# Hybrid decoder trunk: sample states in four portions among blocks 0 to 3, and smaller, fewer loads at the start

## The diff under test

- The sample generator starts in block 0 and gives out 6, 10, 10 and 6 pairs of states after the scans of blocks 0, 1, 2 and 3.
- The first weight chunk (`v0` of layer 0) is loaded as two transfers of 256 columns, and its first readers in layer 0 wait for each half by itself.
- The reset mask `rst` is written by three memsets instead of a load. The gate weights are laid out on the host: `w_glr` and `w_gk2` come in one load each.
- The load of `vecs`, and `nbg` that is made of it, move from the setup to the third tile, with the other constants.
- The first chunk of each scan leaves out the product with the zero state.
- The last tile's final norm adds up its squares, scales and stores by halves.
- The scheduler's model counts two bytes an element, not four, for sources that are bf16.

```diff
+        if n == 0:
+            for i in range(2):
+                c = slice(256 * i, 256 * i + 256)
+                plq.dma(vs[0][:, :, c], todo[0][1][:, :, c], writes=[first[i]])
+            views[order[n][0]] = [b] + vs
+            return
...
     def setup():
         spq.dma(ident.t[:, :], ident_d[:, :], writes=[ident])
-        spq.dma(vec_t.t[:, :], vecs[:, :], writes=[vec_t])
         vcopy(ident_bf.t[:, :], ident.t[:, :], [ident], [ident_bf])
...
+        memset(rst.t[:, :], 1.0, [rst])
+        memset(rst.t[:, 0:128:LS], 0.0, [rst])
+        memset(rst.t[:, 128::128], 0.0, [rst])
+
+    def rest_consts():
+        spq.dma(vec_t.t[:, :], vecs[:, :], writes=[vec_t])
         ts(nbg.t[:, :], vec_t.t[:, V_BGK:V_BGK + 8], -1.0, ALU.mult, [vec_t], [nbg])
-
-    def rest_consts():
-        plq.dma(rst.t[:, :], rst_d[:, :], writes=[rst])
...
     def gla_consts(l):
-        plq.dma(wglr.t[:, :, 0:16], w_in_chunk(l, C_GLR, 16), writes=[wglr])
-        for j in range(4):
-            plq.dma(wgk2.t[32 * j:32 * j + 16, :], w_gk2[l], writes=[wgk2q[j]])
+        plq.dma(wglr.t[:, :, 0:16], w_glr[l], writes=[wglr])
+        plq.dma(wgk2.t[:, :], w_gk2[l], writes=[wgk2])
...
+    def last_half(t, hf):
+        hs = [hB[t].t[:, i * 512:(i + 1) * 512] for i in range(2)]
+        s0, s1 = ssq[0], ssq[1]
+        act(fj.t[:, hf * 512:(hf + 1) * 512], hs[hf], AF.Square, [hH[t][hf]], [fj, ssq[hf]], accum=ssq[hf].t[:, 0:1])
...
+        for i in range(2):
+            stt(hs[i], hs[i], s1.t[:, 0:1], wn.t[:, i * 512:(i + 1) * 512], ALU.mult, ALU.mult, [hH[t][i], s1, wn], [hH[t][i]])
+            spq.dma(dst[:, i * 512:(i + 1) * 512], hs[i], reads=[hH[t][i]])
...
+            if l == 0 and hf == 0:
+                ps = psum()
+                for i in range(2):
+                    c = slice(256 * i, 256 * i + 256)
+                    pe_group([(ps.t[:, c], hn_v(b)[:, kt, j * 128:(j + 1) * 128], view[:, kt, c], kt == 0, kt == KT - 1, True)
+                              for kt in range(KT)], [first[i], hnB[BLK[b][0] + j]], [ps])
...
-                if n % 8 == 7 and n < 31:
+                if n in (5, 15, 25):
                     yield
...
+        if t == 2:
             rest_consts()
...
                 samples = gla_sample(l)
-            else:
-                next(samples, None)
+            next(samples, None)
```

More of the change, by code:

```diff
@@ L164, in build_program @@
     w_in = din("w_in", [DEPTH, D, IN_COLS])
-    w_gk2 = din("w_gk2", [DEPTH, 16, 512])
+    w_gk2 = din("w_gk2", [DEPTH, 128, 512])
+    w_glr = din("w_glr", [DEPTH, 128, KT, 16])
     w_pmT = din("w_pmT", [DEPTH, 4, 128, 128])
@@ L177, in build_program @@
     cmask = din("cmask", [128, 2, 128])
-    rst_d = din("rst", [128, 640])
     ident_d = din("ident", [128, 128])
@@ L381, in fn @@
                 release((sem, 16 * self.cnt[k]), rs, ws)
-            n = 4
+            n = 4 if in_.dtype == F32 else 2
             for s in in_.shape:
@@ L497, in build_program @@
     wgk2 = sbc("wgk2_bf", [128, 512], BF16)
-    wgk2q = [B(wgk2.t) for _ in range(4)]
     wpm = sbc("wpm_bf", [128, 4, 128], BF16)
@@ L540, in build_program @@
     slot_cnt = [0] * NSLOT
+    first = [B(), B()]
     hkb = {0: 0, 1: 4, 2: 93, 3: 97, 4: 61, 5: 65, 6: 69, 7: 73, 8: 8, 9: 12, 10: 16, 11: 20, 12: 77, 13: 81, 14: 85, 15: 89, 16: 45}
@@ L667, in fn @@
             release((slot_sem[k], 16 * slot_cnt[k]), rs, ws)
-        record(POOL, fn, (), [b], 900.0 * len(todo), 0.0, byts=byts)
+        record(POOL, fn, (), [b] + (first if n == NSLOT else []), 900.0 * len(todo), 0.0, byts=byts)
         views[order[n][0]] = [b] + vs
@@ L680, in setup @@
         spq.dma(ident.t[:, :], ident_d[:, :], writes=[ident])
-        spq.dma(vec_t.t[:, :], vecs[:, :], writes=[vec_t])
         vcopy(ident_bf.t[:, :], ident.t[:, :], [ident], [ident_bf])
+        memset(ssq[7].t[:, :], 1.0, [ssq[7]])
+        act(ssq[7].t[:, :], ssq[7].t[:, :], AF.Ln, [ssq[7]], [ssq[7]])
         memset(wglr.t[:, :, :], 0.0, [wglr])
-        memset(wgk2.t[:, :], 0.0, wgk2q)
         memset(bsp.t[:, :, :], 0.0, [bsp])
@@ L762, in norm_final @@
         spq.dma(rows(y_p, y_s, t), src, reads=srcB)
+    def last_half(t, hf):
+        hs = [hB[t].t[:, i * 512:(i + 1) * 512] for i in range(2)]
+        s0, s1 = ssq[0], ssq[1]
+        act(fj.t[:, hf * 512:(hf + 1) * 512], hs[hf], AF.Square, [hH[t][hf]], [fj, ssq[hf]], accum=ssq[hf].t[:, 0:1])
+        if hf == 0:
+            op(DVE, lambda: nc.vector.tensor_scalar(out=s0.t[:, 0:1], in0=s0.t[:, 0:1], scalar1=1.0 / D, scalar2=EPS, op0=ALU.mult, op1=ALU.add),
+               [s0], [s0], 90.0, 90.0)
+            return
+        act(s1.t[:, 0:1], s1.t[:, 0:1], AF.Ln, [s1, s0], [s1], bias=s0.t[:, 0:1], scale=1.0 / D)
+        act(s1.t[:, 0:1], s1.t[:, 0:1], AF.Exp, [s1], [s1], scale=-0.5)
+        dst = rows(y_p, y_s, t)
+        for i in range(2):
+            stt(hs[i], hs[i], s1.t[:, 0:1], wn.t[:, i * 512:(i + 1) * 512], ALU.mult, ALU.mult, [hH[t][i], s1, wn], [hH[t][i]])
+            spq.dma(dst[:, i * 512:(i + 1) * 512], hs[i], reads=[hH[t][i]])
     def rows(src_p, src_s, t):
@@ L782, in gate @@
             ps = psum()
-            pe_group([(ps.t[:, 0:T], wgk2.t[:, h * 128:(h + 1) * 128], glr.t[:, 0:T], True, True)], [glr] + wgk2q, [ps])
+            pe_group([(ps.t[:, 0:T], wgk2.t[:, h * 128:(h + 1) * 128], glr.t[:, 0:T], True, True)], [glr, wgk2], [ps])
             x = lv[h % 2]
@@ L814, in vgrp @@
             s, view = wget(l, "v%d" % hf)
-            ps = proj_tm(s, view, b, j)
+            if l == 0 and hf == 0:
[4 more added lines that the diff above has]
+                              for kt in range(KT)], [first[i], hnB[BLK[b][0] + j]], [ps])
+            else:
+                ps = proj_tm(s, view, b, j)
             if b == 0 and j == 0:
@@ L889, in gla_scan @@
                         e0 = h * 256 + hf * 128
-                        mms.append((osl, v_t[par][:, j, e0:e0 + 128], a.t[:, h, :], True, False, True))
-                        mms.append((osl, Sb[h].t[:, hf * 128:(hf + 1) * 128], kq[:, 0, h, sl], False, True, True))
-                pe_group(mms, [vj[par][j], a] + Sb[2 * h2:2 * h2 + 2] + qB, [ps])
+                        begin = t0 + j == 0
+                        mms.append((osl, v_t[par][:, j, e0:e0 + 128], a.t[:, h, :], True, begin, True))
+                        if not begin:
+                            mms.append((osl, Sb[h].t[:, hf * 128:(hf + 1) * 128], kq[:, 0, h, sl], False, True, True))
+                pe_group(mms, [vj[par][j], a] + (Sb[2 * h2:2 * h2 + 2] + qB if t0 + j else []), [ps])
                 p2 = psum(RECUR)
@@ L1123, in ff2 @@
                 add_half(t, hf, ps)
+                if sl == 3 and l + 1 == DEPTH and t == NTILE - 1:
+                    last_half(t, hf)
+            if sl == 3 and l + 1 == DEPTH and t == NTILE - 1:
+                continue
             if sl == 3:
@@ L1147, in build_program @@
             memset(U[h].t[:, :], 0.0, [U[h]], E=POOL)
-            memset(Sb[h].t[:, :], 0.0, [Sb[h]], E=POOL)
         for b in range(NB):
@@ L1201, in _consts @@
         invc[:, g, :] = 1.0 / np.minimum(w, np.arange(16) + 1)
[L1202 to L1205, removed]
+    return cm, ident, mcol, invc
 def kernel(x_prompt, x_sample, state_gla, state_pool, norm_mix, w_in, w_gk2, b_gk, gla_norm,
@@ L1221 @@
         vecs[:, V_PSC + l * 4:V_PSC + (l + 1) * 4] = f(pool_scale)[l].reshape(4, 128).T
-    cm, ident, mcol, invc, rst = _consts()
+    cm, ident, mcol, invc = _consts()
+    gk2 = np.zeros((DEPTH, 4, 32, 512), np.float32)
+    gk2[:, :, 0:16, :] = f(w_gk2)[:, None]
+    gk2 = gk2.reshape(DEPTH, 128, 512)
+    glr = np.ascontiguousarray(f(w_in)[:, :, C_GLR:C_GLR + 16].reshape(DEPTH, KT, 128, 16).transpose(0, 2, 1, 3))
     w8 = np.swapaxes(f(w_spatial)[:, :, 0:8, 0:8], 2, 3).transpose(0, 2, 1, 3).reshape(DEPTH, 8, 32)
@@ L1225 @@
     shared = {
-        "w_in": f(w_in), "w_gk2": f(w_gk2), "w_pmT": np.ascontiguousarray(np.swapaxes(f(w_pool_mix), 2, 3)),
+        "w_in": f(w_in), "w_gk2": gk2, "w_glr": glr, "w_pmT": np.ascontiguousarray(np.swapaxes(f(w_pool_mix), 2, 3)),
         "w_spT": np.ascontiguousarray(np.swapaxes(f(w_spatial), 2, 3)), "b_spatial": f(b_spatial),
@@ L1229 @@
         "w_ff1": f(w_ff1), "w_ff2": f(w_ff2), "nrows": nrows, "vecs": vecs, "cmask": cm, "ident": ident,
-        "w8rep": rep, "mcol": mcol, "invc": invc, "rst": rst,
+        "w8rep": rep, "mcol": mcol, "invc": invc,
     }
```

## What the kernel has to compute

```python
def mixer_block(h, ...):
    hn = rms_norm(h, norm_mix)
    q, k, v, g_out, g_lr, xp, u, vv, gates = split(hn @ w_in)
    g_log = log_sigmoid(g_lr @ w_gk2 + b_gk) / 16
    o, s_new = gla_mix(q, k, v, g_log, s_gla, chunk)   # S = diag(a) S + k^T v ; o = q S
    branch_a = (rms_norm(o, gla_norm) * silu(g_out)) @ w_br_a
    branch_b = pool_mix(xp, hist) @ w_br_b
    branch_c = spatial_gate(gelu(u), gelu(vv)) @ w_br_c
    merged = sigmoid(ga) * branch_a + sigmoid(gb) * branch_b + sigmoid(gc) * branch_c
    return h + merged @ w_out, s_new, ...

def ffn_block(h, ...):
    a = relu(rms_norm(h, norm_ffn) @ w_ff1)
    return h + (a * a) @ w_ff2
```

## Where the time went without the edit

| what | before |
|---|---|
| median of 3 runs | 2431.46 us (2429.0 to 2438.96) |
| the profiled execution, its time | 2434.85 us |
| span of the profiled core | 2433.8 us (cores 2411.9 to 2433.8) |
| TensorE (PE) busy | 2358.3 us, 97% |
| VectorE (DVE) busy | 1283.2 us, 53% |
| ScalarE (ACT) busy | 874.5 us, 36% |
| GpSimd (POOL) busy | 125.7 us, 5% |
| share of the chain that ended last | PE 91%, DMA 4%, ACT 2%, issue 2%, DVE 2% |

### One profiled run, no edit

How to read it: one execution, slowest core, us unless ns; L and a number is a source line. 1 busy time by engine, 2 the same in 40 slices (tenths; PEclk the granted TensorE clock), 3 DMA queues, 4 the chain that set the end, 5 groups by cost and what they waited for, 6 DMA issues and landing times.

```text
span 2433.8 us, 40722 instructions; the slowest of 8 cores (2411.9 to 2433.8 us)
## 1 busy us (share of the span) xinstructions
PE 2358.3 (97%) x13546; PEld 1239.4 (51%) x13546; DVE 1283.2 (53%) x2266; ACT 874.5 (36%) x1795; POOL 125.7 (5%) x181
## 2 busy tenths in 40 slices
PE   5899899999999999999999998999999999999998
PEld 3555455545445454545555545555554554545453
DVE  4777585444456444434656766744443754434455
ACT  4877553222233111212357576422222321111133
POOL 2001100000000000000000111000000000000000
PEclk9999999999999999999999999999999999999999
DMA  9534956245183040506271357451724522222112
GB/s 170 146 101 98 185 190 124 83 79 123 70 156 53 1 70 1 70 1 105 82 137 49 110 112 174 146 128 65 139 83 85 115 44 35 36 35 36 18 61 87
DMA packets 176579, 219.21 MB, mean 90 GB/s; under 512 B 13786, under 2 KB 160730, under 8 KB 173272
## 3 DMA queue, kind: packets, MB, share of 16 engines
q0 software_dynamic: 82224, 78.49, 23.4%
q1 hardware_dynamic: 94152, 138.12, 17.7%
HBM read 240.48 MB, written 55.05 MB: 121 GB/s over the span
## 4 chain that ended last, share of the span: by engine, by line
PE 91%; DMA 4%; ACT 2%; issue 2%; DVE 2%; DVEq 0%; POOL 0%; ACTq 0%; SPq 0%; POOLq 0%
PE ps L452 90%; PE ps L465 1%; DMA gla_s<-Sf 1%; DMA Sf<-sgla 1%; DMA wring<-w_in 1%; ACT L415 1%; DMA xt<-xp 1%; ACT rsg L415 0%; DVE xn L426 0%; DVE hx L426 0%; DVE tmp L426 0%; ACT Sb L415 0%; ACT go L415 0%; ACT xj L415 0%; DVE hn L435 0%
## 5 line engine op out<-in xcount | busy, mean ns | idle before, releaser
L452 PE MATMUL ps<-hn,wring 128*128 128x384 bf16 (+1 forms) x6400 | 1249.8, 348 | 0.0
L452 PEld LDWEIGHTS ps<-hn,wring 128*128 128x128 bf16 x6400 | 622.5, 98 | 534.0 <-issue 4.5
L452 PE MATMUL ps<-wring,a 128*128 128x512 bf16 x2176 | 477.5, 379 | 0.2 <-DVE a L423 0.2
L415 ACT ACTIVATE rl<-ps 128x384 f32<-128x384 f32 (+1 forms) x320 | 170.7, 534 | 644.4 <-PE ps L452 534.6
L423 DVE TENSOR_TENSOR h<-h,ps 128x512 f32<-128x512 f32 x340 | 233.0, 687 | 257.9 <-PE ps L452 256.3
L423 DVE TENSOR_TENSOR a<-rl 128x384 bf16<-128x384 f32 (+1 forms) x320 | 195.6, 612 | 277.5 <-ACT rl L415 272.6
L452 PEld LDWEIGHTS ps<-wring,a 128*128 128x128 bf16 x2176 | 212.6, 98 | 253.2 <-issue 0.7
L415 ACT ACTIVATE sg<-ps 128x384 f32<-128x384 f32 (+1 forms) x240 | 128.1, 534 | 445.3 <-PE ps L452 318.9
L452 PE MATMUL ps<-wring,hn 128*128 128x512 bf16 x816 | 190.2, 382 | 10.4 <-DMA wring<-w_in 8.2
L423 DVE TENSOR_TENSOR tmp<-sg,ps 128x384 f32<-128x384 f32 (+1 forms) x160 | 97.2, 608 | 155.3 <-ACT sg L415 78.8
L452 PE MATMUL ps<-OBs,wring 128*128 128x384 bf16 (+1 forms) x640 | 143.8, 347 | 0.0
(11 more groups left out here) (140 smaller groups left out, 1763.6 us busy)
## 6 DMA issues: line engine op xcount, KB each, us to landing
wring<-w_ff POOLq DMA_DIRECT2D x32, 1024.0 KB, 14.4
wring<-w_in POOLq DMA_DIRECT2D x30, 1024.0 KB, 17.5
Sf<-sgla SPq DMA_DIRECT2D x64, 256.0 KB, 4.5
gla_s<-Sf SPq DMA_DIRECT2D x64, 256.0 KB, 3.9
H4s<-H_d SPq DMA_DIRECT2D x12, 768.0 KB, 7.3
OBs<-OB_d SPq DMA_DIRECT2D x12, 768.0 KB, 5.2
h_d<-h SPq DMA_DIRECT2D x17, 512.0 KB, 3.2
h<-h_d SPq DMA_DIRECT2D x17, 512.0 KB, 10.1
```

The costliest lines, as they stand in the source:

```text
L415: op(ACT, lambda: nc.scalar.activation(out=now(out), in_=now(in_), func=func, **kw), reads, writes, occ, 125.0, SETS.get(func))
L452: inst = nc.tensor.matmul(now(m[0]), m[1], m[2], start=m[3], stop=m[4], **kw)
```

## Forecast, written ahead of the run

TensorE, busy 97% of the span, was taken as the bound, so only idle stretches and their clock cost could be won: 2431.5 - 22 (states) - 5 (start) - 1 (last norm) gives about 2404 us, range 2389 to 2421.

## Timing with the edit

Change in run time: -0.56%.

The changed kernel takes 2420.26 us (median of 6 runs, 2417.76 to 2423.84), against 2435.21 us for the kernel before, run beside it. The ratio is 0.9944, with a 95% interval of 0.9927 to 0.9961: about 13.6 us of 2431.46. It is faster, but by half of what was forecast. Executions in which the cores of one or both halves of the chip ran at a clearly lower clock are left out of the ratios and of the means over executions. The profiled execution has a span of 2416.7 us on its slowest core, core 0.

A forecast was written before the change was run, and what follows sets the result against it.

The forecast's parts named there:

- The term that was mis-sized: Sample states moved ahead of the weight ring's refill: most of the wait and half the clock loss go, 22 us.
- The clock term: In each layer's refill stretch, a lowered granted clock costs TensorE an estimated 4 us; half was to go.
- A step that was wrong in its cause: The 19.7 us wait for bf16 state copies sits in each layer's last portion, run among block 4 during the refill.
- the sign of the forecast: Whole kernel: faster by over 0.5% with chance 0.82, within 0.5% 0.14, slower 0.04.
- The step that was forecast as harmless: Blocks 1 and 2: ten states at a time still hide; otherwise stalls give back 22 us and 10 more, about 2436 us.
- The start: First waits, 12.7 and 8.2 us: chunk halves let some 24 half-width matmuls begin early; 5 us gained.
- The tail: End of the kernel: the shorter last norm gains 1 us.

The follow-up runs named there:

- the portions alone: The kernel before with only the generator changed: 6, 10, 10 and 6 pairs of states after the scans of blocks 0 to 3; ratio to before 0.9947.
- All but the portions: The changed kernel with eight pairs of states again after each of the scans of blocks 1 to 4; ratio to before 1.0051.

## Review

### Why the gain came, and why it was half of the forecast

**The main cause.** The whole gain, about 13 us (ratio 0.9944), comes from handing the pairs of sample states out earlier. With that edit alone the kernel before measured 0.9947; with everything but that edit it measured 1.0051. The mechanism: TensorE needs bf16 copies of the states (the tile `Sinb`), which are loaded into five buffers, cast, used, updated and stored in a fixed order, and a buffer is loaded again only when its store has landed. Before, the last three pairs of a portion of eight in each layer got their buffers only while the weight ring was being refilled. There a store took 15.56 us and the load behind it 12.36 us in layer 0 (14.52 and 13.33 us in layer 1), against 4.1 us in the median for the state transfers of that core ahead of 245 us. After, all pairs of a layer but one are loaded ahead of the refill, TensorE's wait for the copies falls from 10.9 to 3.7 us in the mean of the cores of the profiled executions, and the granted clock rises from 0.994 to 0.998.

That the refill is what slows the transfers is read from the rows and not shown by a run: the 16 DMA engines are busy to a share of 0.30 from 200 to 240 us and of 1.04 from 240 to 300 us. The Trainium skill's page "DMA: Bandwidth & Descriptors", section "Queues, rings and completion order", says that each DMA engine takes turns between the queues that have work for it. The trace is in line with that, as the state transfers on SyncE's queue slow down beside the ring's loads on GpSimd's, but it does not show the turns themselves.

**The term that was mis-sized: 22 us for the moved states, where about 13 us were measured.** The forecast took 11 us a layer off the time: most of the 19.7 us that TensorE waited for the copies, and half of 8 us of clock loss. Both were read on core 3, the slowest core of one execution. In that execution the wait ran from 2.2 us (core 5) to 19.7 us, 10.9 us in the mean of the eight cores. With the portions alone it fell to 4.4 us, 6.5 us less, and TensorE's waits of all kinds fell from 59.3 to 47.8 us. The clock term was about right: TensorE's busy time fell by 3.5 us (2357.9 to 2354.4, mean of the six cores whose matmul records are complete). The mean span over all executions fell by 12.6 us (2427.3 to 2414.7).

On core 3 itself 23.0 us were won in the profiled executions (2433.8 to 2410.8), which looks like the forecast, but that is chance. Which core waits longest changes from execution to execution: seven of the eight cores were the slowest in one or another of 24. Over all executions core 3 won 15.1 us (2427.8 to 2412.7). And the time is that of whichever core ends last: in the profiled execution with the portions alone that was core 0, at 2417.4 us, which waited 6.7 us in layer 0 for the one load that still fell into the refill. That the measured 2420.26 us lies inside the stated range, by less than 1 us, does not make the term right.

**A step that was wrong in its cause.** The prediction said that the wait sat in the last portion, the one handed out after block 4's scan. It does not. With the loads and stores of the last eight pairs left out, the kernel before took the same time (ratio 0.9999), and the wait stayed at 12.4 us in the mean. TensorE waited for pairs 22 to 24, the end of the portion before, whose loads were issued at 256.7 us and later although they were handed out after block 3's scan: five pairs of that portion had the five buffers, and the first stores that freed one were issued from 243.22 us on. The change moved those three pairs too, to the scan of block 2, so the sign of the forecast was right, for a reason not quite its own. With portions of eight among the same blocks 0 to 3 the last portion again left three loads after 245 us; the wait was 13.6 us, the mean span was that of before (2427.7 us), and the time kept only half of the gain (0.9970). The portion of six of the changed kernel leaves one.

**The step that was forecast as harmless.** The forecast held that ten states at a time in blocks 1 and 2 should still hide, and in effect they did: ahead of the refill of layer 0 no core waited longer than 1.3 us at a time for a state, and the longest new wait there was 3.0 us for the output gate, on the slowest core. Part of the state transfers' cost may still be there: with the transfers of the last six pairs of each layer left out, the changed kernel measured 0.9879, and the mean span of the profiled execution fell by another 6.6 us. Only 1.4 us of that stand in the wait for the copies, so whether the rest comes of the transfers or of the new order of the work is open.

**The start: 5 us forecast, nothing found.** The full change and the portions alone measure the same (0.9944 and 0.9947; mean spans 2414.8 and 2414.7 us), and the changed kernel with its first weight chunk in one piece measured 0.9932, within the intervals. The prediction argued that the second half of the chunk would land about when the whole chunk had, and that some 24 half-width matmuls would run before. The second half landed 2.5 us later (24.33 against 21.88 us on core 3), and TensorE could run only one group of eight half-width matmuls, 1.87 us, on the first half before it stopped again. The first of the two waits, 12.7 us for an instruction behind a small load, was so long on two of the eight cores only; the other six waited 9.7 to 10.6 us for the identity matrix, which the change does not touch. And the waits stand one behind the other, with the weights ending the second: on core 3 the two took 20.9 us before and 21.5 us after.

**The tail: 1 us forecast, 0.2 us found.** On core 3 the last matmul ended 7.5 us before the end of the span before and 7.3 us after. The chain to the end on that core (start us, us, what), before:

```profile
2413.83 12.48 PE ps L452 x57
...
2427.18 1.16 ACT fj L415 x2
...
2429.02 1.28 DVE h L426
```

and of the changed kernel:

```profile
2396.49 12.48 PE ps L452 x57
...
2410.15 1.30 DVE h L426
2411.46 0.06 DVE h L426
2412.13 0.75 DVE h L426
```

The row at 2410.15 us is the scaling of the tile before, which VectorE does first. The squares of the last half take 0.63 us instead of 1.06 for the whole row, but the steps around them give half of that back: from the last addition to the first scaling it is 1.71 us instead of 1.92. The two scalings by halves then take 1.42 us, where one took 1.28.

**What stays open.** All but the portions made the kernel slower (1.0051) with the old portions and cost nothing with the new ones. With the old portions the wait for the copies is 16.1 us in the mean of the cores, 5 us more than before, and TensorE waits 4.4 us for another tile (`xf`), which it did not before. Every edit reorders the list, and the runs do not tell which of the other edits did that. A few us between these kernels can therefore not be put down to one edit.

### What to carry to other kernels

Price a wait on all cores, not on the slowest one's page: that core is the one that was unlucky in this execution, and when its stall is cured another core ends last. Before moving work out of a crowded stretch, list which transfers are issued inside it by their start times; the place in the source where they are handed out says little. Where they go through a few buffers, count how many of a portion find a free one: the rest start only behind the portion's own first stores. A first transfer cut in two pays only if there is enough work on the first half to last until the second lands.

### What was not expected of the hardware

In one execution of one program the wait for the same loads ran from 0.9 us on core 4 to 10.7 us on core 7 in layer 0, and in layer 1 from 0.8 us on core 5 to 9.7 us on core 3. And the first weight chunk, loaded as two halves of its columns in succession on one queue, was complete 2.5 us later than as one transfer in the kernel before (24.33 against 21.88 us, core 3) and 3.2 us later than as one transfer in the otherwise changed kernel (21.16 us); why was not tried.
